# First gate and up weights ahead of the modulation weights with fillers, and the router's steps rearranged with half-width gathering, in a two-layer encoder kernel

## The chip, the cores and the metric

The kernel runs on one core of one Trainium2 chip. The metric is the device time of one execution in microseconds. The core's engines are TensorE (PE in the rows, its weight loads PEld), VectorE (DVE), ScalarE (ACT), GpSimd (POOL) and SyncE (SP), which issues nearly all transfers. TensorE's clock has two levels, 1.2 and 2.4 GHz; the profile gives the granted one as 0.50 and 1.00.

## The reference

Two layers over 256 tokens of width 1024. Each has a token mixer and a channel mixer, both between two norms and modulated by shift, scale and gate, which are products of `silu(c)` with wide weights. The channel mixer is a dense SwiGLU in the first layer and a top-2-of-8 expert SwiGLU in the second.

```python
for l in range(DEPTH):
    shift, scale, gate = ada_modulation(c, w_ada[l, 0], b_ada[l, 0])
    h = rmsnorm(x, g_norm[l, 0]) * (1.0 + scale) + shift
    y = hybrid_mixer(h, ...)                       # ends with @ w_out
    x = x + gate * rmsnorm(y, g_norm[l, 1])
    shift, scale, gate = ada_modulation(c, w_ada[l, 1], b_ada[l, 1])
    h = rmsnorm(x, g_norm[l, 2]) * (1.0 + scale) + shift
    if l % 2 == 0:
        y = (silu(h @ w_gate_d) * (h @ w_up_d)) @ w_down_d
    else:
        y = moe_swiglu(h, ...)
    x = x + gate * rmsnorm(y, g_norm[l, 3])

def moe_swiglu(h, w_router, b_router, w_gate_e, w_up_e, w_down_e):
    logits = t @ w_router + b_router               # t: 256 tokens, 8 experts
    top_val, top_idx = lax.top_k(logits, 2)
    gates = softmax(top_val)
    ...                                            # 512 pairs, sorted by expert
    y = sum over a token's 2 pairs of gates * swiglu(t, expert)
```

## The kernel before

Activations lie transposed, features on partitions, in tiles of 128 features by 256 tokens (`xT`, `hT`: eight each). Every engine runs its own program in a fixed order, and semaphores tie them together. Weights come as tiles of 1 MB into a ring of 7 slots. `weight_uses` lists them in the order of use; SyncE issues them in that order, each after a wait for the last reader of the tile 7 places ahead, so a load whose release is late holds up all behind it. Behind the last of them come the experts' weights in a ring of 14 slots, of which 7 are the old ones.

**First site.** The mixer ends with the output projection (`mixed`, L1209), four pieces of two feature tiles, in the order 2, 3, 0, 1. ScalarE squares each piece (`squares_post`). TensorE sums the squares over features (`partial`, L832) into one row bank, VectorE copies it to `s4` (L1902), a small product gives the mean (L845), fillers (`busy`, L818: products that nobody reads) stand while GpSimd takes the root, and a product with a diagonal lays it over all partitions (L851). VectorE scales y (`post`), x is updated, and the same chain runs once more for the next norm (`stats_pre`), which also holds the modulation product `ada_rows(ADA_NORM[1])` (L865) with four weight tiles. The dense layer's products run as three, on high and low parts of the operands. ScalarE makes the high part of a weight tile, and VectorE the low part by subtraction (L2223); tiles `gate` 0 and `up` 0 are numbers 0 and 1 of these splits. In ScalarE's program split 0 stands behind the squares of the first two pieces, then come the squares of the third, split 1, and the squares of the fourth:

```python
            squares_post(0, *OUT_ORDER[0:2])
            split(0)
            squares_post(0, OUT_ORDER[2])
            split(1)
            squares_post(0, OUT_ORDER[3])
```

VectorE does its two subtractions ahead of `post(0)`, that is of the copy to `s4`. The scaled tiles of h (L1920) become the high part `h_hi` on ScalarE, one after the other, and `gu_first` (L902) starts on the first; it goes on with the low parts `h_lo`. VectorE then subtracts for split 2 and adds the two halves of the first tile's sums (L2238).

**Router.** TensorE computes the logits' partial sums from `hT` (L1282), transposes `hT` to token rows in the four banks of `Y` (L1286), and adds the partial sums up (L1292) once VectorE has copied them to `s4`. VectorE adds the bias (L2264), finds the top two, makes one-hot masks (L2278) and their sum `Mm` (`routed`). ScalarE copies the four banks as high parts `htok_hi`, VectorE subtracts for the low parts `htok_lo` (L2284). Five small products of `Mm` with a triangle and with ones give each pair's rank within its expert; VectorE works out each pair's `slot`, and the selection matrix `sel` (two blocks of 128 tokens by 512 pairs, L2305 and L2308) is one where a token has that slot. The gather is a product of token rows with `sel`: for each of eight feature tiles, two token blocks by high and low part, 32 products of 512 columns (L1312, L1313), in banks `xg_banks`: two of `PG`, four of `Y`, two of `TRB`. ScalarE evicts the even ones to `xs`, VectorE the odd ones (L2325). When all are there, GpSimd copies the first expert's columns to `xe` (L2532), and TensorE starts on the experts, one after the other, with a loop body for each size of expert (L1348 and below).

Of the kernel before, what the change touches and what calls it, by code (L numbers as in the profile page):

```python
# [16 lines left out]
F32 = mybir.dt.float32  # L17
# [3 lines left out]
ALU = mybir.AluOpType  # L21
# [3 lines left out]
P = 128  # L25
T, D, L = 256, 1024, 2
TB = T // P
# [89 lines left out]
def weight_uses():  # L117
# [20 lines left out]
    ada(ADA_NORM[1])  # L138
    for s in range(STAGES):
        uses.extend([("gate", 0, s), ("up", 0, s)])  # L140
        if s == 1:
            ada(ADA_DENSE)
        uses.append(("down", 0, s))
# [144 lines left out]
def build(nc, ap, out, ypairs):  # L288
# [13 lines left out]
    with ExitStack() as ctx:  # L302
# [491 lines left out]
        def _(pe):  # L794
# [99 lines left out]
            def gu_first():  # L894

                for d in range(2):
                    pe.wait_ge(split_lo, d + 1)
                    for k in range(KD):
                        if d == 0:
                            pe.wait_ge(h_ready, KD + k + 1)  # L900
                        c = slice(k * SW, k * SW + P)
                        mm(PG[:, d, 0:T], w_hi[d][:, c], h_hi[:, k, :], start=(k == 0), stop=False, skip_group_check=True)  # L902
                        mm(PG[:, d, 0:T], w_lo[d][:, c], h_hi[:, k, :], start=False, stop=False, skip_group_check=True)
# [380 lines left out]
            for k in range(KD):  # L1284
                for b in range(TB):
                    last = nc.tensor.transpose(Y[:, 2 * b + k // 4, (k % 4) * P:(k % 4 + 1) * P],  # L1286
                                               hT[:, k, b * P:(b + 1) * P], ident)
            last.then_inc(y_full, 1)
# [4 lines left out]
            last.then_inc(tr_full, 1)  # L1293

            bank = take_tr("rank")
            pe.wait_ge(routed, 1)
            mm(bank[:, 0:NE], tri, Mm[:, 0, :], start=True, stop=True)
            mm(bank[:, NE:2 * NE], ones[:, :], Mm[:, 0, :], start=True, stop=False)
            mm(bank[:, NE:2 * NE], tri, Mm[:, 1, :], start=False, stop=True)
            mm(bank[:, 2 * NE:3 * NE], ones[:, :], Mm[:, 0, :], start=True, stop=False)  # L1300
            mm(bank[:, 2 * NE:3 * NE], ones[:, :], Mm[:, 1, :], start=False, stop=True).then_inc(tr_full, 1)


            pe.wait_ge(htok_ready, 4)
            pe.wait_ge(hlo_ready, 4)
            pe.wait_ge(sel_ready, TB)
            pe.wait_ge(*tr_done("logit"))
            pe.wait_ge(*tr_done("rank"))
            for k in range(KD):
                f = slice(k * P, (k + 1) * P)  # L1310
                for b in range(TB):
                    mm(xg_banks[k], htok_hi[:, b, f], sel[:, b, :], start=(b == 0), stop=False)  # L1312
                    last = mm(xg_banks[k], htok_lo[:, b, f], sel[:, b, :], start=False, stop=(b == TB - 1))  # L1313
                last.then_inc(xg_full, 1)
            pe.wait_ge(xs_ready, KD)
# [559 lines left out]
        def _(ve):  # L1875
# [405 lines left out]
            for q in range(4):  # L2281
                o = slice((q % 2) * 512, (q % 2 + 1) * 512)
                ve.wait_ge(htok_ready, q + 1)
                V.tensor_tensor(htok_lo[:, q // 2, o], Y[:, q, :], htok_hi[:, q // 2, o].bitcast(F32),  # L2284
                                ALU.subtract).then_inc(hlo_ready, 1)
# [18 lines left out]
            for b in range(TB):  # L2304
                mark(V.tensor_scalar(sel[:, b, :], iota, slot[:, 2 * b:2 * b + 1], None, ALU.is_equal))  # L2305
            settle()
            for b in range(TB):
                V.scalar_tensor_tensor(sel[:, b, :], iota, slot[:, 2 * b + 1:2 * b + 2], sel[:, b, :].bitcast(F32),  # L2308
                                       ALU.is_equal, ALU.add).then_inc(sel_ready, 1)
# [257 lines left out]
```

## Time and profile before

| | us |
|---|---|
| median of 3 runs | 1731.34 (1731.25 to 1742.16) |
| profiled execution, time | 1729.92 |
| profiled execution, span from first to last instruction | 1728.1 |
| TensorE busy in the span | 1510.0 |
| VectorE busy | 731.6 |
| ScalarE busy | 561.6 |
| GpSimd busy | 63.2 |

The times of the rows below are counted from the span's start. The profiled execution's own time is 1.8 more than its span. The first site lies at 207 to 243, the router at 686 to 711. The mean granted clock of the span is 0.944.

### The profile page before, as it was taken

The numbers are of one execution on the slowest core, as the hardware profiler recorded it, in microseconds if no ns is written. First come the engines' busy times: TensorE is split into PE (matmuls) and PEld (weight loads), VectorE is DVE, ScalarE is ACT, GpSimd is POOL, SyncE is SP. The second block draws the span as 40 slices with busy tenths as digits, with TensorE's granted clock in tenths as the row PEclk, the third lists the DMA queues.
The fourth block names the chain that finished last, engine by engine and source line by source line (L and its number), as shares of the span: only waits on it lengthen the run. The fifth ranks groups of instructions, "written<-read, shape, count | busy, mean of one in ns | idle before, by whom it ended". The sixth has DMA issues, their size and how long they took to land.

```text
span 1728.1 us, 29764 instructions
## 1 busy us (share of the span) xinstructions
PE 1510.0 (87%) x12028; PEld 1196.6 (69%) x12029; DVE 731.6 (42%) x1054; ACT 561.6 (32%) x777; POOL 63.2 (4%) x66
## 2 busy tenths in 40 slices
PE   5999989999999999665659999989996569999894
PEld 3868768999976776544447875489995458888552
DVE  2263165665534523300017871167661036666212
ACT  2134144444322321100007760055551035554101
POOL 0010000000010001000000000000000000000002
PEclk9999999999999999788878999989998879999898
DMA  9726466545452437499999999996667996555794
GB/s 356 274 99 240 179 244 269 198 176 203 140 190 73 171 146 288 193 424 423 425 424 427 413 389 414 425 391 262 262 250 295 424 423 268 219 219 219 301 426 153
DMA packets 74557, 488.85 MB, mean 283 GB/s; under 512 B 9792, under 2 KB 13920, under 8 KB 16544
## 3 DMA queue, kind: packets, MB, share of 16 engines
q1 hardware_dynamic: 72176, 479.94, 69.3%
q10 hardware_dynamic: 1648, 4.59, 0.7%
q8 instruction: 114, 1.87, 0.4%
q0 software_dynamic: 576, 2.10, 0.4%
q14 instruction: 43, 0.35, 0.1%
HBM read 482.66 MB, written 3.93 MB: 282 GB/s over the span
## 4 chain that ended last, share of the span: by engine, by line
PE 79%; DMA 10%; issue 4%; DVE 3%; ACT 2%; SPq 1%; POOL 1%; ACTq 0%; POOLq 0%; DVEq 0%
PE PG L1348 9%; DMA arena<-in_experts 6%; PE PG L921 6%; PE Y L947 5%; PE PG L1458 5%; PE PG L1392 5%; PE Y L1360 4%; PE TRB L1392 4%; PE Y L1420 4%; PE Y L955 3%; PE PG L923 3%; PE TRB L1398 3%; PE Y L1209 3%; PE PG L1398 3%; PE TRB L865 3%
## 5 line engine op out<-in xcount | busy, mean ns | idle before, releaser
L1348 PE MATMUL PG<-ring,mixT 128*32 128x128 f32 (+1 forms) x1920 | 117.0, 348 | 64.3 <-issue 64.3
L1541 ACT ACTIVATE parts<-ring 128x2048 fp32r<-128x2048 f32 x84 | 157.3, 1901 | 15.1 <-DMA ring<-in_weights 10.8
L2353 DVE COPY arena<-TRB 128x64 f32<-128x64 f32 (+1 forms) x70 | 17.6, 252 | 340.8 <-PE TRB L1334 340.8
L1348 PEld LDWEIGHTS PG<-ring,mixT 128*32 128x32 f32 (+1 forms) x1920 | 90.3, 138 | 94.7 <-issue 79.6
L921 PE MATMUL PG<-h_parts,parts 128*128 128x512 f32 x432 | 152.8, 394 | 1.4 <-DVE arena L2238 1.4
L1541 ACT ACTIVATE rope<-PG 64x128 f32<-64x128 f32 (+2 forms) x84 | 27.2, 324 | 377.9 <-PE PG L1348 353.5
L1348 PE MATMUL PG<-arena,mixT 128*32 128x128 f32 (+1 forms) x1664 | 100.0, 345 | 42.6 <-issue 42.6
L1348 PEld LDWEIGHTS PG<-arena,mixT 128*32 128x32 f32 (+1 forms) x1664 | 76.4, 135 | 70.4 <-issue 56.8
L923 PE MATMUL PG<-h_parts,parts 128*128 128x256 f32 x432 | 121.8, 282 | 0.0
L2223 DVE TENSOR_TENSOR parts<-ring,parts 128x2048 fp32r<-128x2048 f32 x42 | 95.1, 2290 | 39.1 <-ACT parts L1541 38.9
L2337 DVE TENSOR_TENSOR ring_parts<-ring,parts 128x2048 fp32r<-128x2048 f32 x42 | 95.0, 2288 | 20.3 <-PE Y L1411 18.0
L2337 DVE TENSOR_TENSOR parts<-arena,parts 128x2048 fp32r<-128x2048 f32 x42 | 95.3, 2288 | 17.5 <-PE Y L1411 14.9
L921 PEld LDWEIGHTS PG<-h_parts,parts 128*128 128x128 f32 x432 | 81.2, 188 | 19.4 <-DVE arena L2238 1.6
L947 PE MATMUL Y<-hT,ring 128*128 128x256 f32 x416 | 93.4, 385 | 0.0
L947 PEld LDWEIGHTS Y<-hT,ring 128*128 128x128 f32 x416 | 79.4, 193 | 11.6 <-issue 0.8
L923 PEld LDWEIGHTS PG<-h_parts,parts 128*128 128x128 f32 x432 | 81.3, 188 | 0.0
L1541 ACT ACTIVATE parts<-arena 128x2048 fp32r<-128x2048 f32 x42 | 78.9, 1902 | 3.6 <-PE PG L1458 3.6
L889 PE MATMUL Y<-parts 128*128 128x256 f32 x224 | 63.4, 283 | 0.2 <-DVE parts L2247 0.2
L891 PE MATMUL Y<-parts 128*128 128x256 f32 x224 | 63.4, 283 | 0.0
L890 PE MATMUL Y<-parts 128*128 128x256 f32 x224 | 63.4, 283 | 0.0
L1392 PEld LDWEIGHTS PG<-h_parts,scr_parts 128*128 128x128 f32 x224 | 37.3, 198 | 36.4 <-ACT scr_parts L1541 20.5
L1392 PE MATMUL PG<-h_parts,scr_parts 128*128 128x320 f32 (+1 forms) x224 | 45.7, 348 | 19.2 <-ACT scr_parts L1541 19.2
(366 smaller groups left out, 2721.4 us busy)
## 6 DMA issues: line engine op xcount, KB each, us to landing
ring<-in_experts SPq DMA_DIRECT2D x168, 1024.0 KB, 12.6
arena<-in_experts SPq DMA_DIRECT2D x168, 1024.0 KB, 16.3
ring<-in_weights SPq DMA_DIRECT2D x116, 1024.0 KB, 6.6
ring<-in_weights SPq DMA_DIRECT2D x4, 512.0 KB, 4.3
ypairs<-hT ACTq DMA_DIRECT2D x3, 512.0 KB, 6.6
tok<-in_x SPq DMA_DIRECT2D x1, 1024.0 KB, 9.3
result<-scr SPq DMA_DIRECT2D x2, 512.0 KB, 2.6
ring<-in_weights SPq DMA_DIRECT2D x2, 432.0 KB, 6.3
```

The lines of the kernel that those rows point to most:

```text
L921: mm(PG[:, m, :].rearrange("p (i t) -> p i t", i=2), w_hi[d % SPLITS][:, c], h_parts[:, :, k, :], start=(k == 0), stop=False, skip_group_c ...
L923: last = mm(PG[:, m, 0:T], w_lo[d % SPLITS][:, c], h_hi[:, k, :], start=False, stop=(k == KD - 1), skip_group_check=True)
L947: last = mm(bank_part, ring[:, s, k, c:c + m], hT[:, k, :], start=(k == 0), stop=(k == KD - 1))
L1348: last = mm(bank[i * n:(i + 1) * n, 0:width], xe[:, k, 0:n], w[k // 4][:, k % 4, i * width:(i + 1) * width], start=(k == 0), stop=(k == KD ...
L1360: last = mm(o, actT[:, s % 2, f, 0:n], w[:, f, c:c + width], start=(s == 0 and f == 0), stop=(s == STAGES - 1 and f == 1))
L1392: last = mm(both, hi[:, k, i // 2, i % 2, :], h_parts[:, :, h * KD // 2 + k, 0:n], start=(h == 0 and k == 0), stop=False, skip_group_check ...
L1398: last = mm(bank[:, 0:n], lo[:, k, i // 2, i % 2, :], h_parts[:, 0, h * KD // 2 + k, 0:n], start=False, stop=(h == 1 and k == KD // 2 - 1) ...
L1420: last = mm(o, a[:, s % 2, f, :], w[:, f, c:c + width], start=(opens and s == 0 and f == 0), stop=(closes and s == STAGES - 1 and f == 1))
L1458: last = mm(bank, x[j][:, h * KD // 2 + k, :], w[:, k, :], start=(opens and k == 0), stop=(closes and k == KD // 2 - 1))
L1541: return nc.scalar.activation(out_, in_, func, **kw)
L2223: V.tensor_tensor(w_lo[d % SPLITS], ring[:, slot_of[slot_of_dense(d)], :, :].rearrange("p k c -> p (k c)"), w_hi[d % SPLITS].bitcast(F32), ...
L2337: V.tensor_tensor(w_lo_e[q % SLOTS_E], ring_e[q % SLOTS_E].rearrange("p k c -> p (k c)"), w_hi_e[q % HI].bitcast(F32), ALU.subtract).then_ ...
```

## The change

The list of weights puts `gate` 0 and `up` 0 ahead of the four tiles of `ADA_NORM[1]`; the data are packed in the same order. `gu_first` begins with three filler calls. In the router, only the first two feature tiles are transposed ahead of the logits' sum, and the other six behind it. Two filler calls stand ahead of the rank products, which are three instead of five, and four behind them. VectorE makes the low parts of the second token block (`low_rows(1)`) behind the selection, and the selection in two halves of 256 pairs. The gather does the first four feature tiles in halves for three of the four parts, as each half of `sel` comes, then their fourth part at full width, and the other four tiles at full width.

```diff
--- before.py
+++ after.py
@@ -135,9 +135,10 @@
 
     ada(*ADA_START)
     mixer(0)
-    ada(ADA_NORM[1])
     for s in range(STAGES):
         uses.extend([("gate", 0, s), ("up", 0, s)])
+        if s == 0:
+            ada(ADA_NORM[1])
         if s == 1:
             ada(ADA_DENSE)
         uses.append(("down", 0, s))
@@ -893,6 +894,7 @@
 
             def gu_first():
 
+                busy(PG[:, 1, :], 3)
                 for d in range(2):
                     pe.wait_ge(split_lo, d + 1)
                     for k in range(KD):
@@ -1281,38 +1283,58 @@
                 g = 32 * (k % 4)
                 last = mm(bank[g:g + 32, 0:T], wr[:, k, :], hT[:, k, :], start=(k < 4), stop=(k >= 4))
             last.then_inc(tr_full, 1)
-            for k in range(KD):
-                for b in range(TB):
-                    last = nc.tensor.transpose(Y[:, 2 * b + k // 4, (k % 4) * P:(k % 4 + 1) * P],
-                                               hT[:, k, b * P:(b + 1) * P], ident)
-            last.then_inc(y_full, 1)
+            def turn_rows(*tiles):
+                for k in tiles:
+                    for b in range(TB):
+                        last = nc.tensor.transpose(Y[:, 2 * b + k // 4, (k % 4) * P:(k % 4 + 1) * P],
+                                                   hT[:, k, b * P:(b + 1) * P], ident)
+                return last
+
+            turn_rows(0, 1)
             bank = take_tr("logit")
             pe.wait_ge(*tr_done("router"))
             for b in range(TB):
                 last = mm(bank[:, b * NE:(b + 1) * NE], s4[:, b * P:(b + 1) * P], strip_sum, start=True, stop=True)
             last.then_inc(tr_full, 1)
+            turn_rows(*range(2, KD)).then_inc(y_full, 1)
 
             bank = take_tr("rank")
+            busy(bank, 2)
             pe.wait_ge(routed, 1)
-            mm(bank[:, 0:NE], tri, Mm[:, 0, :], start=True, stop=True)
-            mm(bank[:, NE:2 * NE], ones[:, :], Mm[:, 0, :], start=True, stop=False)
-            mm(bank[:, NE:2 * NE], tri, Mm[:, 1, :], start=False, stop=True)
-            mm(bank[:, 2 * NE:3 * NE], ones[:, :], Mm[:, 0, :], start=True, stop=False)
-            mm(bank[:, 2 * NE:3 * NE], ones[:, :], Mm[:, 1, :], start=False, stop=True).then_inc(tr_full, 1)
-
+            two = bank[:, NE:3 * NE].rearrange("p (i e) -> p i e", i=2)
+            mm(bank[:, 0:2 * NE], tri, Mm.rearrange("p b e -> p (b e)"), start=True, stop=False, skip_group_check=True)
+            mm(two, ones[:, :], Mm[:, 0:1, :].to_broadcast([P, 2, NE]), start=False, stop=False, skip_group_check=True)
+            mm(bank[:, 2 * NE:3 * NE], ones[:, :], Mm[:, 1, :], start=False, stop=True,
+               skip_group_check=True).then_inc(tr_full, 1)
+
+
+            busy(xg_banks[0], 4)
+
+            def gather(k, b, part, columns, first=False):
+                return mm(xg_banks[k][:, columns], part[:, b, k * P:(k + 1) * P], sel[:, b, columns],
+                          start=first, stop=(b == TB - 1 and part is htok_lo), skip_group_check=True)
 
             pe.wait_ge(htok_ready, 4)
+            pe.wait_ge(hlo_ready, 2)
+            for i in range(2):
+                columns = slice(i * PAIRS // 2, (i + 1) * PAIRS // 2)
+                pe.wait_ge(sel_ready, TB * (i + 1))
+                for k in range(KD // 2):
+                    gather(k, 0, htok_hi, columns, first=(i == 0))
+                    gather(k, 0, htok_lo, columns)
+                    gather(k, 1, htok_hi, columns)
+            every = slice(0, PAIRS)
+            pe.wait_ge(hlo_ready, 3)
+            for k in range(KD // 2):
+                gather(k, 1, htok_lo, every).then_inc(xg_full, 1)
             pe.wait_ge(hlo_ready, 4)
-            pe.wait_ge(sel_ready, TB)
             pe.wait_ge(*tr_done("logit"))
             pe.wait_ge(*tr_done("rank"))
-            for k in range(KD):
-                f = slice(k * P, (k + 1) * P)
-                for b in range(TB):
-                    mm(xg_banks[k], htok_hi[:, b, f], sel[:, b, :], start=(b == 0), stop=False)
-                    last = mm(xg_banks[k], htok_lo[:, b, f], sel[:, b, :], start=False, stop=(b == TB - 1))
-                last.then_inc(xg_full, 1)
-            pe.wait_ge(xs_ready, KD)
+            for k in range(KD // 2, KD):
+                gather(k, 0, htok_hi, every, first=True)
+                gather(k, 0, htok_lo, every)
+                gather(k, 1, htok_hi, every)
+                gather(k, 1, htok_lo, every).then_inc(xg_full, 1)
             pe.wait_ge(table_ready, 1)
             pe.sem_inc(ye_ready, 2)
             def landed_unit(e, *unit):
@@ -2278,11 +2300,15 @@
                     mark(V.tensor_scalar(oh[:, b, c, :], iota[:, 0:NE], ixf[:, b, c:c + 1], None, ALU.is_equal))
             settle()
             V.tensor_tensor(Mm, oh[:, :, 0, :], oh[:, :, 1, :], ALU.add).then_inc(routed, 1)
-            for q in range(4):
-                o = slice((q % 2) * 512, (q % 2 + 1) * 512)
-                ve.wait_ge(htok_ready, q + 1)
-                V.tensor_tensor(htok_lo[:, q // 2, o], Y[:, q, :], htok_hi[:, q // 2, o].bitcast(F32),
-                                ALU.subtract).then_inc(hlo_ready, 1)
+
+            def low_rows(b):
+                for q in (2 * b, 2 * b + 1):
+                    o = slice((q % 2) * 512, (q % 2 + 1) * 512)
+                    ve.wait_ge(htok_ready, q + 1)
+                    V.tensor_tensor(htok_lo[:, b, o], Y[:, q, :], htok_hi[:, b, o].bitcast(F32),
+                                    ALU.subtract).then_inc(hlo_ready, 1)
+
+            low_rows(0)
             bank, free = tr_item("rank")
             mark(V.tensor_copy(total, bank[:, 2 * NE:3 * NE]))
             settle()
@@ -2301,12 +2327,14 @@
             settle()
             mark(V.tensor_reduce(slot, ohp.rearrange("p b c e -> p (b c) e"), AX.X, ALU.add))
             settle()
-            for b in range(TB):
-                mark(V.tensor_scalar(sel[:, b, :], iota, slot[:, 2 * b:2 * b + 1], None, ALU.is_equal))
-            settle()
-            for b in range(TB):
-                V.scalar_tensor_tensor(sel[:, b, :], iota, slot[:, 2 * b + 1:2 * b + 2], sel[:, b, :].bitcast(F32),
-                                       ALU.is_equal, ALU.add).then_inc(sel_ready, 1)
+            for o in (slice(0, PAIRS // 2), slice(PAIRS // 2, PAIRS)):
+                for b in range(TB):
+                    mark(V.tensor_scalar(sel[:, b, o], iota[:, o], slot[:, 2 * b:2 * b + 1], None, ALU.is_equal))
+                settle()
+                for b in range(TB):
+                    V.scalar_tensor_tensor(sel[:, b, o], iota[:, o], slot[:, 2 * b + 1:2 * b + 2], sel[:, b, o].bitcast(F32),
+                                           ALU.is_equal, ALU.add).then_inc(sel_ready, 1)
+            low_rows(1)
             ve.wait_ge(*tr_done("rank"))
             mark(V.tensor_copy(row_of[:, :], slot))
             settle()
```

## Rows read from the trace of the kernel before

**Rows 1.** Page, part 4: the chain that ended last, shares by engine
```profile
PE 79%; DMA 10%; issue 4%; DVE 3%; ACT 2%; SPq 1%; POOL 1%; ACTq 0%; POOLq 0%; DVEq 0%
```

**Rows 2.** Chain in order of time, first site: start, us, what
```profile
207.58 6.93 DMA ring<-in_weights
214.53 1.92 ACT parts L1541
216.47 2.29 DVE parts L2223
```

**Rows 3.** Timeline, end of the second mixer: start, us, instruction, idle before
```profile
662.68 7.17 PE L1209 MATMUL Y<-mixT,ring 128*128 128x256 f32 x32
...
671.22 0.42 DVE L1902 COPY s<-TRB 128x256 f32<-128x256 f32 x1 [20.95 <-PE TRB L832]
...
682.15 1.54 PE L818 MATMUL TRB<-con 128*128 128x256 f32 x6
...
685.16 3.26 DVE L1920 SCALAR_TENSOR_TENSOR hT<-xT,gs,rope 128x256 f32<-128x256 f32 x8
```

**Rows 4.** Timeline, first site (same columns)
```profile
208.05 7.17 PE L1209 MATMUL Y<-mixT,ring 128*128 128x256 f32 x32
212.09 1.91 ACT L1541 ACTIVATE parts<-ring 128x2048 fp32r<-128x2048 f32 x1 [10.82 <-DMA ring<-in_weights]
...
218.68 0.42 DVE L1902 COPY s<-TRB 128x256 f32<-128x256 f32 x1
...
233.05 3.25 DVE L1920 SCALAR_TENSOR_TENSOR hT<-xT,gs,rope 128x256 f32<-128x256 f32 x8
...
234.22 0.36 PE L902 MATMUL PG<-h_parts,parts 128*128 128x256 f32 x1 [1.45 <-ACT h_parts L1541]
...
242.45 0.69 DVE L2238 TENSOR_TENSOR arena<-PG,arena 128x512 f32<-128x512 f32 x1 [0.70 <-ACT arena L1541]
```

**Rows 5.** Windows: length; PE, PEld, DVE, ACT, POOL busy; clock, DMA share, GB/s
```profile
234.00:235.00 1.00, 0.79 (x4) 0.77 (x5) 1.00 (x3) 1.00 (x4) 0.00 (x0) 0.75 1.01 426
...
693.00:694.00 1.00, 0.00 (x0) 0.00 (x1) 0.93 (x7) 1.00 (x4) 0.00 (x0) 1.00 1.06 451
...
695.00:696.00 1.00, 0.28 (x3) 0.19 (x2) 1.00 (x3) 0.04 (x1) 0.00 (x0) 0.65 1.00 426
...
699.00:700.00 1.00, 0.00 (x0) 0.00 (x0) 1.00 (x3) 0.00 (x0) 0.00 (x0) 0.50 0.08 33
...
706.00:707.00 1.00, 1.00 (x6) 0.83 (x5) 0.36 (x1) 0.31 (x1) 0.00 (x0) 1.00 0.00 0
```

**Rows 6.** Chain in order of time, router
```profile
689.66 1.90 PE Y L1286 x16
...
691.94 0.19 DVE ccol L2264
...
693.88 2.39 DVE h_parts L2284 x4
...
700.22 0.77 PE PG L1312
...
702.26 0.43 PE PG L1312
...
708.69 0.23 PE TRB L1313
...
710.36 0.70 DVE arena L2325
```

**Rows 7.** Timeline, router: ScalarE's copies and VectorE's selection
```profile
693.00 2.04 ACT L1541 ACTIVATE h_parts<-Y 128x512 fp32r<-128x512 f32 x4
...
697.67 0.88 DVE L2305 TENSOR_SCALAR parts<-con,ccol 128x512 fp32r<-128x512 f32 x2
698.59 1.41 DVE L2308 SCALAR_TENSOR_TENSOR parts<-con,ccol,parts 128x512 fp32r<-128x512 f32 x2
```

**Rows 8.** Timeline of SyncE's queue: next issue of expert weights
```profile
720.73 7.98 SPq L761 DMA_DIRECT2D ring<-in_experts  x7
```

## The prediction

> **What bounds the kernel now.** I read the chain that ended last by engine first. Nearly all of it is TensorE's work, and 4% is "issue", time in which the engine waited for nothing visible [rows 1]. The change touches two short stretches where the chain leaves TensorE, so I then read the chain in order of time there, and the timeline for what each other engine did.
>
> First site, between the first mixer's output projection and the dense gate product. The chain goes from the `up` load, issued at 207.58 and landed at 214.5, to its split on ScalarE and on to VectorE's subtraction [rows 2]. The reader is to see that the split stands in the way of the norm, on two engines: the projection ended at 208.05 + 7.17 = 215.22, but VectorE could copy the row of sums (`s4`) only at 218.68 [rows 4], after its subtractions (2.29 each), and ScalarE's last square stood behind a split until 216.45 [rows 2]. The second mixer has the same steps with no split among them: its projection ended at 669.85 and the copy came at 671.22, 1.37 later [rows 3].
>
> Second site, the router. The chain runs in series: 16 transposes, the logits, the top two, the four subtractions for `htok_lo` (2.39), rank, slot, selection, 32 gather products, the last eviction [rows 6]. From the logits (691.94) to the gather (700.22) TensorE has only the rank products.
>
> Then the granted clock. It was 1.00 (2.4 GHz) in 693 to 694 although TensorE did nothing there, fell during 695 to 696 to 0.50 (1.2 GHz), and was 1.00 again in 706 to 707 [rows 5]. A gather product takes 0.43 at the low level and 0.23 at the high one [rows 6]. At the first site it fell in 234 to 235, after TensorE had waited 1.45 for the first half of h [rows 4, 5].
>
> **The change, part by part.**
>
> *Loads.* The first `gate` and `up` tiles move ahead of four modulation tiles on SyncE's queue. A tile is 1 MB; at 426 GB/s [rows 5] that is 2.46 each, so both arrive some 4 x 2.46 = 9.8 earlier: `gate` at about 202 instead of 212.1, `up` by about 205 (its own release comes earlier as well). ScalarE had been idle for 10.82 before the first split [rows 4], so that split falls into idle time. The second stands behind the squares of the third output tile, whose projection ended before 208.05; split 1.92 and subtraction 2.29 [rows 2] end by about 212.4, before 215.22. So both leave the path, and the copy comes at 215.22 + 1.37 = 216.59 instead of 218.68: **2.09**.
>
> What the four moved loads cost: the last of them now gets the release that `up` had, 207.58, and by the same 6.93 [rows 2] it lands at 214.5. TensorE reads it behind the `s4` copy (216.59), so at least 2.1 later: no cost. If it came after that, TensorE's queue would hold the next norm's sums, and VectorE and ScalarE behind them, for each us of delay. `down` of stage 0 keeps its release, the end of the projection; the second `gate` and `up` now wait for the early splits and not for the modulation product, so they only come sooner.
>
> From the copy to the first scaled tile of h the second mixer takes 685.16 - 671.22 = 13.94 [rows 3] and the first site 233.05 - 218.68 = 14.37 [rows 4]. The first site lost the 0.43 after a longer TensorE pause, which the change shortens to that of the second mixer; the modulation product lies beside the update of x, as before. I take the **0.43** (bounds 0 to 0.43). First scaled tile: 230.5.
>
> *Fillers before the gate product.* Three calls took 1.54 at the high level [rows 3], and TensorE had 1.45 idle there [rows 4]: they delay the first product by about 0.1. If the clock stays up, the products that ran slowly are no longer late. What is late next is VectorE: its third subtraction stands ahead of the sum of the first tile, and VectorE idled only 0.70 before that sum [rows 4]. So at most 0.70, and I take **0.6**. If the clock is low, the fillers take twice as long, 3.1, of which 1.6 is delay, partly won back by the fast products behind them: bound -0.4. Site one: 2.09 + 0.43 + 0.6 = **3.1** (bounds 1.7 to 3.2).
>
> *Logits before the other transposes.* Twelve of 16 transposes, 12/16 x 1.90 = 1.4 [rows 6], go behind the logits, but these must still wait for VectorE's copy of 0.42 that starts when the router's sums end (as in rows 3), so some 0.3 of it remains: logits, and all up to the one-hot masks, **1.1** earlier. The transposes then end at about 692.1, 0.5 later than now, and ScalarE's copies of them (0.51 each [rows 7]) start at about 692.25 instead of 693.0, because what held them then was the exponential of the gates, which also comes 1.1 earlier.
>
> *Two subtractions after the selection.* `routed` comes at 693.88 - 1.1 = 692.8. The two fillers ahead of the rank products (1.03) begin after the transposes and end at 693.2, so rank starts some 0.2 later than it could. VectorE's first two subtractions (0.6 each) wait for the second copy at 693.3 and end at 694.0; three rank products in place of five end at about the same time. VectorE goes on with rank at 694.0 instead of 693.88 + 2.39 = 696.27: 2.2 in all, and the selection starts at 697.67 - 2.2 = 695.5.
>
> *Half-width selection.* Full width took 0.88 + 1.41 [rows 7]. A two-input operation on 256 columns takes 3.26 / 8 = 0.41 [rows 3] against 0.70 on 512; with the same ratio the comparison takes 0.26. One half: 2 x 0.26 + 2 x 0.41 + two short settles = 1.4 (bounds 1.15, half the full width, and 2.3, nothing saved). First half ready at 696.9, second at 698.3, the two late subtractions at 698.9 and 699.5. First gather product at about **697.1** instead of 700.22.
>
> *Gather.* The same columns: 24 half-width products (0.115 at the high level, 0.215 at the low) and 20 full ones. At the high level 24 x 0.115 = 2.8 and 20 x 0.23 = 4.6: no half, and neither late subtraction, is waited for (the first late one is needed at 699.9). Last product done at 704.5 + 0.2, last eviction at 704.8 instead of 710.36: **5.5**. VectorE's weights of the gates, which stood ahead of its evictions, end by about 700.5, as the first odd tile fills.
>
> The clock decides this. Four fillers (2.05) follow rank until about 696.1, so the longest pause is 1.0, where it was 4.9 behind the rank products (695.28 to 700.22 [rows 5, 6]). No row shows just this pattern; the nearest is the first site, a longer pause of 1.45 and then the fall, so I take the high level, by no wide margin. At the low level for as long as before (700.22 to 705.7, 5.5): 24 x 0.215 = 5.2, one full product, then 19 x 0.23 = 4.4, last eviction at 707.2: **3.1**.
>
> The Trainium skill ("TensorE: Matmul & The Clock Gate", Part 4: PE-mode transpose) says that transposes do not count as work for the clock. By that the twelve moved ones would not carry it, and the low-level sum would hold. The trace speaks against it, without settling it: after 16 transposes the clock stood at 1.00 through 693 to 694 and fell only after the pause [rows 5, 6].
>
> *What becomes of it.* Prefetched expert weights had stopped arriving during 699 to 700 (DMA share 0.08 [rows 5]), and SyncE's queue issued the next load only at 720.73 [rows 8], when the first expert's products released a tile. So an earlier first expert issues every later load earlier, and the stretch where weights bound the experts moves as a whole.
>
> Sum: 3.1 + 5.5 = **8.6**. The profiled execution took 1729.92, which gives 1721.3; the median of the runs shown is 1.4 higher, and I forecast on it: 1731.34 - 8.6 = **1722.7**.
>
> **The rivals.** (a) The clock falls all the same, at the gather and before the gate product. For it: pauses remain at both, and it fell after similar ones. Against: they are shorter than the ones after which it fell. It gives 2.09 + 0.43 - 0.4 = 2.1 at the first site and 3.1 at the router: 5.2, or **1726.1**.
> (b) The router's gain is absorbed by the experts' weights, because loads and not the first expert time what follows. For it: DMA is 10% of the chain [rows 1]. Against: the pause of the queue until 720.73 [rows 8]. Then 3.1 is left: **1728.2**.
> (c) Slower: "issue". Its 4% of 1728.1 is 69 [rows 1]. The changed program puts more and other instructions ahead of the experts' loops; should TensorE wait longer there at each change of body, 8.6 of it, an eighth more, cancels the gain, and a fifth more gives **1736**. Nothing in the rows says that the place of code matters.
>
> **How the numbers follow.** Forecast 0.55, (a) 0.27, (b) 0.06, (c) 0.06; 0.06 for more gain than the sum. Range: the best bounds (3.2, and 0.5 more from shorter halves) on the lower of the two bases give 1720.7, and I go to 1718.5 for run against run; up to (b), 1728. A measurement here tells about 1% (17) from no change. Of the cases only a large form of (c) passes it upwards, and downwards nothing that I can name: faster 0.05, same 0.92, slower 0.03.
>
> **What would show it.** First site: `s4` copied 1.4 after the projection's end, both splits before it, the clock at 1.00 in the first gate products, and VectorE without a pause before the first sum. Router: first gather product 7.4 after the router's sums rather than 10.6; its half-width products 0.115 apart; last eviction 5.5 earlier, and the queue's next expert load earlier by the same. I am wrong if gather products stand 0.2 apart for long, if the modulation product waits for its last tile, or if the pauses between experts change.

## The result and the profile after

The changed kernel takes **1718.43** (median of 6 runs, 1716.15 to 1722.21) against 1730.49 for six runs of the kernel before: a ratio of 0.9923, interval 0.9901 to 0.9945. By this ratio the change takes 13.3 off, between 9.5 and 17.1; the two medians themselves lie 12.06 apart. The forecast gain of 8.6 lies just outside of the interval, and the median just below the range given (1718.5).

The profiled execution took 1717.92 (span 1716.1, mean clock 0.950), 12.0 less than the one of before. I split these 12.0 at points that both traces have: the copy of `s4` at the end of the second mixer, the end of the last eviction, and the first product of the experts. The timeline at the first, to be held against the 671.22 of [rows 3]:

```profile
659.44 7.17 PE L1211 MATMUL Y<-mixT,ring 128*128 128x256 f32 x32
...
667.97 0.42 DVE L1924 COPY s<-TRB 128x256 f32<-128x256 f32 x1 [20.95 <-PE TRB L833]
```

671.22 - 667.97 = **3.25** from the first site. The first site itself, in the timeline:

```profile
207.99 7.17 PE L1211 MATMUL Y<-mixT,ring 128*128 128x256 f32 x32
208.02 1.90 ACT L1563 ACTIVATE parts<-ring 128x2048 fp32r<-128x2048 f32 x1
209.95 2.29 DVE L2245 TENSOR_TENSOR parts<-ring,parts 128x2048 fp32r<-128x2048 f32 x1 [4.61 <-ACT parts L1563]
...
216.52 0.42 DVE L1924 COPY s<-TRB 128x256 f32<-128x256 f32 x1 [4.28 <-PE TRB L833]
...
230.39 3.26 DVE L1942 SCALAR_TENSOR_TENSOR hT<-xT,gs,rope 128x256 f32<-128x256 f32 x8
...
231.56 0.36 PE L904 MATMUL PG<-h_parts,parts 128*128 128x256 f32 x1 [0.15 <-ACT h_parts L1563]
...
239.24 0.69 DVE L2260 TENSOR_TENSOR arena<-PG,arena 128x512 f32<-128x512 f32 x1 [0.15 <-ACT arena L1563]
```

The reader is to see the second subtraction done at 212.24, 4.28 before the copy of `s4` that it used to hold up [rows 4], and TensorE idle 0.15 where it had been idle 1.45. Counted from the end of the projection (215.22 before, 215.16 after), the copy came at +1.36 instead of +3.46; from there to the first scaled tile 13.87 instead of 14.37; from there to the first sum 8.85 instead of 9.40. The 0.50 between the copy and the first scaled tile goes with the clock: behind the later copy TensorE ran at 0.50 in the middle of that stretch, and behind the earlier one at 1.00. The windows (columns as in [rows 5]), first before the change, then after it, and the one that holds the first gate products after it:

```profile
221.22:223.22 2.00, 2.00 (x13) 1.33 (x16) 0.65 (x3) 0.00 (x0) 0.00 (x0) 0.50 0.00 0
```

```profile
221.16:223.16 2.00, 2.00 (x44) 1.17 (x36) 2.00 (x6) 0.63 (x1) 2.00 (x4) 1.00 0.96 406
...
231.00:232.00 1.00, 0.84 (x5) 0.43 (x5) 1.00 (x4) 1.00 (x3) 0.00 (x0) 1.00 1.03 434
```

Below, a time with a plus sign at the first site counts from the end of the projection, and at the router from the end of the router's sums.

The router, in the chain in order of time:

```profile
686.40 0.59 PE Y L1289 x4
...
687.60 1.38 PE Y L1289 x12
...
689.62 1.29 DVE h_parts L2308 x2
...
692.30 0.63 DVE parts L2332 x2
...
692.96 0.89 DVE parts L2335 x2
693.85 0.14 issue
693.98 0.96 PE PG L1314 x6
...
699.87 1.89 PE TRB L1314 x8
...
701.78 0.70 DVE arena L2353
```

The router's sums end at 686.40 (before 689.66 [rows 6]). Twelve transposes now lie behind the logits (687.01 to 687.60 in the full chain), two subtractions, 1.29 in all, stand ahead of the rank where four, 2.39 in all, stood, and a half of the selection takes 692.30 to 693.85. The gather starts at +7.58 (before +10.55), and the last eviction ends at 702.47 (before 711.05, the 0.70 that starts at 710.36 in [rows 6]). That is 8.58 earlier in all, and 8.58 - 3.25 = **5.33** from the router. The windows have the clock at 1.00 all the way:

```profile
692.00:693.00 1.00, 0.29 (x2) 0.00 (x0) 0.90 (x5) 0.00 (x0) 0.00 (x0) 1.00 1.00 426
694.00:695.00 1.00, 1.00 (x8) 1.00 (x9) 0.96 (x4) 0.00 (x0) 0.00 (x0) 1.00 1.02 434
700.00:701.00 1.00, 1.00 (x6) 0.82 (x5) 0.60 (x1) 0.16 (x1) 0.00 (x0) 1.00 0.00 0
```

So far 8.58 where 8.6 was forecast. But the first product of the experts comes 10.61 earlier. The end of the chain between eviction and experts, first before the change, then after it:

```profile
710.36 0.70 DVE arena L2325
...
712.75 1.86 POOL mixT L2532
714.61 2.28 issue
716.89 1.25 PE PG L1348 x17
```

```profile
701.78 0.70 DVE arena L2353
...
704.19 1.86 POOL mixT L2560
706.04 0.24 issue
706.28 3.22 PE PG L1370 x64
```

GpSimd's copy to `xe` ends about 3.56 after the last eviction in both. Before, TensorE then took another 2.28 for which the profile shows no work; after, 0.24. From eviction to first product that is 716.89 - 711.05 = 5.84 against 706.28 - 702.47 = 3.81: **2.03** that no step of the prediction contains. SyncE's next expert load, which follows from it, was issued at 709.67 instead of 720.73 [rows 8], 11.06 earlier. The remaining 12.0 - 10.61 = 1.4 falls behind the first product (1011.2 before, 1009.8 after); the profiled executions below, which share that code, range from 1005.9 to 1014.9 there, so it has no cause that could be read.

### The profile page after: what moved, and what is told of

Same layout as the page of the kernel before. It is cut to its first block, busy times and chain, and to the rows that moved or that the text cites. A ratio compares the mean times of both kernels' runs of the same rounds, so it can differ in the third digit from the quotient of the medians.

```text
span 1716.1 us, 29819 instructions
## 1 busy us (share of the span) xinstructions
PE 1512.4 (88%) x12054; PEld 1200.4 (70%) x12055; DVE 732.0 (43%) x1058; ACT 561.5 (33%) x777; POOL 63.2 (4%) x66
## 3 DMA queue, kind: packets, MB, share of 16 engines
q8 instruction: 114, 1.87, 0.4%
## 4 chain that ended last, share of the span: by engine, by line
PE 79%; DMA 10%; issue 5%; DVE 3%; ACT 2%; POOL 1%; SPq 1%; ACTq 0%; POOLq 0%; DVEq 0%
PE PG L1370 9%; PE PG L923 6%; PE Y L949 5%; PE PG L1414 5%; PE PG L1480 5%; PE TRB L1414 4%; DMA arena<-in_experts 4%; PE Y L1382 4%; PE Y L1442 4%; DMA ring<-in_experts 4%; PE Y L1211 3%; PE Y L957 3%; PE PG L925 3%; PE TRB L1420 3%; PE PG L1420 3%
## 5 line engine op out<-in xcount | busy, mean ns | idle before, releaser
L1370 PE MATMUL PG<-arena,mixT 128*32 128x128 f32 (+1 forms) x1664 | 103.6, 357 | 41.3 <-issue 41.3
```

Of the source, the lines that this page charges most:

```text
L1370: last = mm(bank[i * n:(i + 1) * n, 0:width], xe[:, k, 0:n], w[k // 4][:, k % 4, i * width:(i + 1) * width], start=(k == 0), stop=(k == KD ...
```

## The experiments

**Place of the code, first pair.** Between eviction and first product no operation had changed, so I first took up rival (c) with the other sign: that it matters where TensorE's code lies. One kernel adds only instructions to the kernel before, tiny products at the start of TensorE's program that nobody reads:

```diff
             pe.wait_ge(const_set, 3)
+            for _ in range(13):
+                mm(PG[:, 1, 0:8], ones[:, :], ones[:, 0:8], start=True, stop=True)
```

> The kernel before, with 13 tiny products that nobody reads at TensorE's start, where it waits 11 us for its input anyway; they add 52 TensorE instructions, as many as the change does, and nothing else. Sum theory (the steps at the two sites make the gain, and the experts' stage moves as a whole): no change, ratio 1.000, and TensorE's wait between the last gather product and the first expert product stays 6.6. Place theory (the excess of the gain over the sum comes from where TensorE's code lies): that wait falls to about 4.5, as in the changed kernel, and the time falls by 2 to 3.5 us, ratio about 0.998.

1728.45, ratio 1.0002 (0.9987 to 1.0017); eviction to first product 5.38 (before 5.84). The other does the same to the changed kernel with 51 products:

```diff
             pe.wait_ge(const_set, 3)
+            for _ in range(51):
+                mm(PG[:, 1, 0:8], ones[:, :], ones[:, 0:8], start=True, stop=True)
```

> The changed kernel with 51 tiny products that nobody reads at TensorE's start, 204 more TensorE instructions, so that its code lies 256 instructions behind that of the kernel before. Sum theory: as the changed kernel, ratio to before 0.9925. Place theory: if code is fetched in pieces of 16 KB, as the instruction queue's packets are, the pieces lie as before, the wait before the first expert product is 2 longer than in the changed kernel, and the ratio is about 0.994.

1728.73, ratio 0.999 (0.9979 to 1.0002). The whole time says little, because the filling was badly chosen: the 51 products took 21.93 at the start of the program and put everything behind them late (`s4` of the second mixer at 676.95 instead of 667.97). What can be read is the stretch in question: eviction to first product 3.80, as without them. Moving the code by these two amounts doesn't bring the wait back, and doesn't take it away. The theory falls as far as two displacements can test it.

**The two sites apart.** The order of the loads alone, on the kernel before:

```diff
     mixer(0)
-    ada(ADA_NORM[1])
     for s in range(STAGES):
         uses.extend([("gate", 0, s), ("up", 0, s)])
+        if s == 0:
+            ada(ADA_NORM[1])
```

> The kernel before with the order of the loads alone changed; TensorE's program has the same length as before. Sum theory: the end of the second output projection comes 2.5 earlier (2.09 + 0.43), the clock still falls before the dense gate product, and the time falls by 2.5, ratio 0.9985. Place theory says the same here, with the wait before the first expert product at 6.6, since no code moved.

1726.99, ratio 0.9985 (0.9976 to 0.9993); eviction to first product 5.75. At the first site the copy of `s4` comes at +1.37 and the first scaled tile at +15.22, as in the changed kernel, but the first sum at +25.27 instead of +24.08: without the fillers the clock falls in the gate products, and VectorE is idle 1.34 before that sum (timeline, then a window from between):

```profile
230.98 0.36 PE L903 MATMUL PG<-h_parts,parts 128*128 128x256 f32 x1 [1.45 <-ACT h_parts L1542]
...
239.85 0.69 DVE L2239 TENSOR_TENSOR arena<-PG,arena 128x512 f32<-128x512 f32 x1 [1.34 <-ACT arena L1542]
```

```profile
233.00:234.00 1.00, 1.00 (x5) 1.00 (x6) 1.00 (x5) 1.00 (x3) 0.00 (x0) 0.50 1.04 442
```

The router's part alone is the changed kernel with the loads in their old order and without the three filler calls ahead of the gate product:

```diff
-        if s == 0:
-            ada(ADA_NORM[1])
...
-                busy(PG[:, 1, :], 3)
```

(The four modulation tiles stand ahead of the loop again, and three tiny products at the start keep the count of instructions.)

> The kernel before with the router part of the change alone; three tiny products at the start of TensorE's program stand in for the three fillers before the dense gate product, so that its code lies as in the changed kernel. Sum theory: last eviction 5.4 earlier counted from the end of the second projection, the time falls by 5.4, ratio 0.9969. Place theory: the wait before the first expert product is 4.5 as well, and the time falls by 7.5 to 9, ratio about 0.995.

1722.2, ratio 0.9957 (0.9941 to 0.9972); router's sums to last eviction 16.03 (before 21.38, changed kernel 16.07), eviction to first product 3.81. So the 2 us belong to the router's hunk of the diff.

**The wait.** That hunk takes out one line that the prediction never names: TensorE's `pe.wait_ge(xs_ready, KD)`, the wait for all eight evictions. Out of the kernel before it comes alone:

```diff
                 last.then_inc(xg_full, 1)
-            pe.wait_ge(xs_ready, KD)
             pe.wait_ge(table_ready, 1)
```

> The kernel before without one line, TensorE's own wait for all eight evictions (xs_ready) ahead of the experts; GpSimd still waits for them before it copies the first expert's columns, and TensorE waits for that copy. The diff takes this line away and the prediction didn't name it. Missed-wait theory (the excess over the sum at the entry of the experts is this wait: with it TensorE branches to the first expert's code only after the last eviction, and the code comes later than the copy): the time from the end of the last eviction to the first expert product falls from 5.4 to 5.8 down to 3.8, and the time falls by about 2, ratio 0.9988. Pattern theory (the new gather's instructions bring the code earlier): 5.4 to 5.8 as before, ratio 1.000.

And back into the changed kernel:

```diff
                 gather(k, 1, htok_lo, every).then_inc(xg_full, 1)
+            pe.wait_ge(xs_ready, KD)
             pe.wait_ge(table_ready, 1)
```

> The changed kernel with that wait of TensorE put back ahead of the experts. Missed-wait theory: eviction to first expert product 5.4 to 5.8 instead of 3.8, the time 2 longer than that of the changed kernel, ratio to before about 0.9935. Pattern theory: 3.8 and 0.9923 as for the changed kernel.

The same end of the chain, first without the wait in the kernel before, then with it in the changed kernel:

```profile
712.50 1.86 POOL mixT L2531
714.36 0.24 issue
714.60 1.46 PE PG L1347 x21
```

```profile
704.05 1.86 POOL mixT L2561
705.91 2.71 issue
708.62 0.39 PE PG L1371
```

Taken out of the kernel before, the wait shortens the way from eviction to first product from 5.84 to 3.81; put back into the changed kernel, it lengthens it from 3.81 to 6.28, more than the 5.4 to 5.8 expected. GpSimd's copy ends 3.56 behind the eviction in all four. The cause of the longer entry is the wait. The whole times can't show it: 1730.15, ratio 0.9987 (0.9970 to 1.0005), without the wait in the kernel before, an interval that holds a gain of 2.0 (0.9988) and also none; and 1721.12, ratio 0.9938 (0.9916 to 0.9959), with the wait back, an interval that holds the changed kernel's 0.9923. So it isn't shown how much of the shorter entry reaches the end. The kernel with the wait back is the one that the prediction in fact described: 0.0062 x 1731.56 = 10.7 off, interval 7.1 to 14.5, with the forecast 8.6 inside.

Why the wait costs anything, when the first product waits for the copy in any case: behind it in TensorE's program stand the load of the first expert's row count into a register, a tree of branches on it, and the body for that size, which begins with the wait for `xe`. With the wait, all of that starts after the last eviction and outlasts GpSimd's copy. The traffic by queue (packets, MB, share) shows that instructions are fetched in this stretch. With the wait, in the 3 us that begin 0.05 after the eviction's end, kernel before:

```profile
q8 instruction: 1, 0.02, 2.3%
```

In the 5 us up to the eviction's end, in the changed kernel:

```profile
q8 instruction: 2, 0.03, 3.8%
```

By the page's table of queues (114 packets of q8, 1.87 MB, in both kernels) one is 16 KB of code. In the kernel before none came in the 5 us ahead of the eviction's end. With the wait put back none came there either, and two came in the 3 us behind it. Without the wait, in the kernel before, one came ahead of it and one behind; the changed kernel, too, has one behind, besides the two ahead. The Trainium skill ("Runtime: NRT & Kernel Launch", Instruction fetch mechanics) says that code is fetched in blocks of 16 KiB by the sequencer's own queue, in sequence, and that a taken branch to a block that isn't there stops the engine until it has come. The size of the packets and their moving with the wait agree. But fetching isn't the last step: with the wait, the last packet ahead of the first product ended at about 713.6 in the kernel before and 704.7 in the changed one, 3.3 and 3.9 ahead of that product. That q8 serves TensorE is my reading, since no view names the engine of a queue. No run took apart how much of the 2.0 to 2.5 is fetching and how much the register's load and the branches.

**The router's fillers.** The changed kernel without the six calls:

```diff
-            busy(bank, 2)
...
-            busy(xg_banks[0], 4)
```

> The changed kernel without the router's six filler calls (two ahead of the rank products, four behind them). Clock theory of the prediction: the granted clock is 0.50 for a good part of the gather, whose half-width products stand 0.2 apart, and the last eviction comes 2.2 later (2.4 for the gather at the low level, 0.2 won at the rank products). Rival: the clock stays up anyway, and the last eviction comes 0.2 earlier.

```profile
693.38 1.62 PE L1312 MATMUL PG<-parts,h_parts 128*128 128x256 f32 x6 [3.46 <-DVE parts L2333]
```

```profile
693.70:694.70 1.00, 1.00 (x6) 1.00 (x6) 0.96 (x4) 0.00 (x0) 0.00 (x0) 0.50 0.99 418
```

The gather starts at the same +7.58, but six half-width products take 1.62 (0.96 in the changed kernel) at clock 0.50, and the last eviction ends at +17.90 instead of +16.07: in these two executions the fillers are worth 1.83. The rank comes at +4.43 in both, so the two calls ahead of it cost nothing, where the prediction charged about 0.2. The whole time, 1718.88 (0.9930, 0.9906 to 0.9954), doesn't separate the two kernels.

Fillers alone in the kernel before, two calls ahead of the rank and nine behind it:

```diff
+            busy(bank, 2)
             pe.wait_ge(routed, 1)
...
+            busy(xg_banks[0], 9)
```

> The kernel before with fillers in the router and nothing else: two calls ahead of the rank products and nine (4.6) behind them. Clock theory: the gather runs at the high level from its start at 10.5 behind the router's sums, 32 products in 7.4 in place of 10.1, the last eviction 2.7 earlier, time 2.7 less, ratio 0.9984. Rival: the two idle us between the transposes and the rank products are enough for a fall in part of the gather: 1 to 2 earlier.

```profile
695.04 6.97 PE L818 MATMUL PG<-con 128*128 128x256 f32 x18
701.66 0.58 PE L1314 MATMUL PG<-parts,h_parts 128*128 128x512 f32 x1
```

A miss. The clock had fallen before the fillers began, so nine calls took 6.97 instead of the 4.6 that nine take at 0.51, and pushed the gather back by 2.0 (+12.54). Its products then ran 0.23 apart; the last eviction ended 0.33 earlier, at +21.05. The time, 1726.18, ratio 0.9975 (0.9963 to 0.9987), is 2 to 6 lower than before, while the first product of the profiled execution is only 1.4 earlier; where the rest came from stays open.

**The halves.** Selection and gather at full width:

```diff
-            for i in range(2):
-                columns = slice(i * PAIRS // 2, (i + 1) * PAIRS // 2)
+            for i in range(1):
+                columns = slice(0, PAIRS)
...
-            for o in (slice(0, PAIRS // 2), slice(PAIRS // 2, PAIRS)):
+            for o in (slice(0, PAIRS),):
```

> The changed kernel with selection and gather of the first four feature tiles at full width in one piece. By the prediction's prices the first gather product comes 0.7 to 0.9 later, the products behind it take the same 2.8 for 12 in place of 24, and the last eviction comes 0.7 later. Rival: the halves win nothing, because the two late subtractions or the evictions hold the gather: 0 to 0.1 later.

```profile
695.44 2.06 PE L1314 MATMUL PG<-parts,h_parts 128*128 128x512 f32 x5 [2.49 <-DVE parts L2335]
```

```profile
695.40:696.40 1.00, 0.96 (x3) 0.81 (x4) 1.00 (x2) 0.00 (x0) 0.00 (x0) 0.77 1.01 426
...
697.40:698.40 1.00, 1.00 (x4) 0.81 (x3) 0.00 (x0) 0.00 (x0) 0.00 (x0) 0.50 0.04 16
```

1720.88, ratio 0.9931 (0.9909 to 0.9952). The gather starts 0.80 later (+8.38), as the lengths of the operations say, but the eviction ends 2.28 later (+18.35): TensorE's pause behind the fillers has grown from 1.70 to 2.49, and the clock falls as the gather begins.

**VectorE's order.** The two late subtractions ahead of the rank again:

```diff
             low_rows(0)
+            low_rows(1)
...
-            low_rows(1)
```

> The changed kernel with all four subtractions for the low parts ahead of rank, as before the change. By the prediction's prices rank and all behind it come 1.2 to 1.3 later, the gather starts 1.3 later, and its pause grows to 4.6 minus the fillers' 2.0, so that the clock falls for part of it: last eviction 1.3 later if the clock holds, 2 to 3.5 later if it falls.

```profile
694.93 1.62 PE L1314 MATMUL PG<-parts,h_parts 128*128 128x256 f32 x6 [2.88 <-DVE parts L2336]
```

```profile
695.20:696.20 1.00, 1.00 (x6) 1.00 (x6) 0.96 (x4) 0.00 (x0) 0.00 (x0) 0.50 0.26 107
```

One execution, 1720.85. The rank comes 1.19 later (+5.62), the gather as much (+8.77), and the eviction 3.94 later (+20.01, where 2 to 3.5 was expected if the clock fell), since the clock stood at 0.50 by then.

**The transposes.** All sixteen ahead of the logits again:

```diff
-            turn_rows(0, 1)
+            turn_rows(*range(KD)).then_inc(y_full, 1)
...
-            turn_rows(*range(2, KD)).then_inc(y_full, 1)
```

> The changed kernel with all 16 transposes ahead of the logits, as before the change. By the prediction's prices the logits come 1.05 later and so does all behind them, last eviction 1.05 later, if the clock holds; nothing waits for the transposes' earlier end. By the rule that transposes don't carry the clock nothing would change in the clock here.

```profile
692.07 3.40 PE L819 MATMUL PG<-con 128*128 128x256 f32 x8
695.59 0.61 PE L1313 MATMUL PG<-parts,h_parts 128*128 128x256 f32 x2
```

```profile
693.91:695.91 2.00, 1.88 (x5) 1.02 (x4) 1.96 (x6) 0.00 (x0) 0.00 (x0) 0.51 1.06 446
```

One execution, 1718.29. Logits 1.05 later (+2.28), and with them everything up to the last eviction, 1.06 later. The four filler calls behind the rank took 3.40 (1.97 in the changed kernel): they began at a clock of 1.00, which fell to 0.50 some 0.4 later. The gather began at 0.50 too, and the clock was back at 1.00 from 696.0, so that its first six half-width products took 1.09 instead of 0.96.

**The fillers ahead of the gate product.** Taken out of the changed kernel:

```diff
             def gu_first():
 
-                busy(PG[:, 1, :], 3)
```

> The changed kernel without the three filler calls ahead of the dense gate product. Clock theory: the clock falls at the first gate products, and from the first scaled tile of h to the first sum of the dense layer it takes 9.4 to 10.1 in place of 8.85; 0.6 to 1.2 lost. Rival (the fall depends on when in the kernel's run the pause comes, and the shorter pause of this order may not bring it): 8.85 as with the fillers.

```profile
242.93 0.69 DVE L2259 TENSOR_TENSOR arena<-PG,arena 128x512 f32<-128x512 f32 x1 [1.19 <-ACT arena L1562]
```

One execution, 1716.02, at the lower end of the changed kernel's spread (1716.15 to 1722.21), so the whole time doesn't show what these fillers are worth. At the site the first sum comes at +25.13 instead of +24.08: 1.05 lost, and VectorE's pause before it is 1.19 long where it was 0.15.

## Why the prediction was wrong

**The step that failed** is "What becomes of it". It carries the last eviction over to the first expert as though nothing between them changed, and so the sum has no term for the removed `pe.wait_ge(xs_ready, KD)`. The line stands in the diff, among the gather's. It looks redundant, since the copy to `xe`, for which the first product waits, itself waits for the same evictions; but it held back what TensorE does between the gather and the first expert's body. In the trace of before this was visible too: the last rows of the router's chain have 2.28 of "issue" between GpSimd's copy and the first product. I read "issue" only as a share of the whole (rival (c)) and not at this place. The step is worth 2.03 in the profiled execution, 2.47 by putting the wait back, 2.03 by taking it out of the kernel before. Not all "issue" is of this kind: the timeline of before gives it for the idle time ahead of the first gather product too,

```profile
700.22 0.77 PE L1312 MATMUL PG<-parts,h_parts 128*128 128x512 f32 x1 [4.93 <-issue]
```

where TensorE was waiting for VectorE's selection, which ran until 700.00 [rows 7].

The median lies 4.27 below the forecast. Of this, 0.85 is the base (1730.49 now, 1731.34 then) and 3.46 the larger gain (12.06 against 8.6); the entry explains 2.03 of that, and the 1.4 behind the first product has no known cause. So it was partly by chance that the median fell below the range, by 0.07.

**The named terms** came out as forecast, 8.58 against 8.6, and most of their mechanisms held:

- Splits off the path: 2.09 forecast, 2.10 measured. The moved modulation tiles cost nothing.
- From the copy to the first scaled tile: 0.43 forecast, 0.50 measured. The prediction put it down to a shorter pause of TensorE; what the windows add is that the clock was at 0.50 there before and at 1.00 after.
- Fillers ahead of the gate product: 0.6 forecast, 0.55 measured against the kernel before. Against the changed order without them they are worth 1.05 or 1.19. The bound "at most 0.70" was VectorE's pause of one execution, in which the clock fell at one moment; with another moment of the fall the pause is longer. In the two executions in which the clock stayed up without fillers (13 tiny products, the router's part alone) there was nothing for them to win.
- Logits 1.1 forecast, 1.04 measured. Rank 2.2 forecast, 2.09 measured. One half of the selection 1.4 forecast; 0.62 + 0.04 + 0.88 = 1.54 or so measured. Start of the gather 3.1 forecast, 2.97 measured. Last eviction 5.5 forecast, 5.33 measured, with the clock at 1.00 throughout.

**The clock** was the doubtful part. At the gather it stayed at 1.00 through a pause of 1.70, where I had reckoned with 1.0 at most, so that the high level held there partly by luck; it fell in the kernels whose pause there was 2.49, 2.88 and 3.46. At the first site the same pause of 1.45 was followed by the fall in the kernel before, with the load order alone, and in the three kernels that lack the wait, lack the gate fillers, or have fillers in the router alone; with 13 tiny products, and with the router's part alone, it wasn't (first sum 8.9 after the scaled tile, no pause to speak of). What told them apart stays open, and a fall that comes in one kernel's execution and not in another's is no fixed price. Of the rule in the Trainium skill ("TensorE: Matmul & The Clock Gate", Part 4: PE-mode transpose) that transposes do not count as work for the clock the runs decide nothing: with all transposes first the clock fell in the four filler calls, but there TensorE had also been idle for 1.06 ahead of the rank products, where the changed kernel has no such pause.

**What a part is worth** I had reasoned only half rightly. I put the halves down as an earlier start of the gather (0.80, as measured) and the late subtractions as an earlier rank (1.19). Taken out one at a time they cost 2.28 and 3.94 in the executions profiled, as each lengthens the pause behind which the clock falls.

**The rivals.** (a) would have had gather products 0.2 apart; they stood 0.12 apart. (b) would have kept the first expert's lead from the end; 10.61 of lead at the first product was 12.0 at the end, and the router's part alone, without the first site, took 7.4 off the whole time (0.0043 x 1729.69; 4.8 to 10.2). Between, the lead at GpSimd's copies for the experts went from 8.6 to 12.4 and down to 6.0, as pauses between bodies differ from trace to trace: one of 10.12 before stands against 5.13 after, in the chains:

```profile
1304.27 10.12 issue
```

```profile
1298.27 5.13 issue
```

(c) didn't come: of two kernels with their code moved, the one with 13 products has an entry 0.46 shorter, and the one with 51 the same. But its part of the profile, "issue", was where the missing 2 us stood.

## What to carry to other kernels

Price every removed line of a diff, waits that look redundant included: here a wait ahead of a register load, branches and a loop body cost 2.0 to 2.5, although that body waits for something later anyway. Look at "issue" in the chain at each place the change touches, and not only at its share of the whole. A filler is worth what it keeps at the high clock, less what it costs where it runs at the low one: nine calls that began at the low level pushed the gather back by 2.0 and won 0.33 at the last eviction. Take the worth of each part by taking it out of the finished kernel, since parts that shorten the same pause don't add up: out of the router the fillers, the halves and the late subtractions cost 1.83, 2.28 and 3.94, together more than its whole gain of 5.33.

## What was unexpected

The entry to the first expert took 5.3 to 6.3 with the wait and 3.80 or 3.81 in every kernel without it. Filler calls that ran for the most part at the low level took 0.77 and 0.85 each (6.97 / 9 and 3.40 / 4) instead of 0.5. 51 products of eight columns at the start of the program took 21.93, 0.43 each, as much as a product of 512 columns at the low level [rows 6], though the clock was at 1.00.
